# A two-scan encoder block: the jobs beside both scans take other places, and the second scan starts with no tile ahead of it

### What is the reference?

```python
h = rmsnorm(x, norm1_w)
p = h @ w_in                              # 1024 -> r, k, v, wa (decay and rate), g, and b, c, h of a short convolution
ps = p + mu * (0.5 * (p[t-1] + p[t+1]) - p)          # token shift on the r, k, v, wa, g columns
w  = exp(-0.606531 * sigmoid(w0 + tanh(xw) @ w_up))  # per direction, as are a and kd
a  = sigmoid(a0 + xa @ a_up);  kd = k * (1 + (a - 1) * k_a);  kk = normalised (k * k_k)
# per head of 64, a forward and a backward scan over 2048 positions:
state = state * w_t - (state @ kk_t) outer (kk_t * a_t) + v_t outer kd_t;   y_t = state @ r_t
y = groupnorm(y_f + y_b) + bonus_f + bonus_b         # bonus = sum(r * kd * r_k) * v
o = concat(y * (sigmoid(xg) @ g_up), b * conv3(c * h))
x = x + o @ w_out
out = rmsnorm(x + swiglu(rmsnorm(x, norm2_w)))
```

### What was edited?

In the far scan the TensorE order changes in four places: the half tile of slot 2 stands behind the level and not inside it; the transposes of the keys (`turn_k`) stand ahead of the level's products; the scores of the next step, and the second `run_s`, stand behind the level's half tile. The four products for the own backward direction go from slots 13 to 16 into slots 10, 15, 11, 16; their sum (`decay_sums`) moves out of the tail, and their keys and removal go between the tail's two `run_s`. ScalarE's copy of each segment's last tile comes later in its slot.

In the own scan the three slots ahead go, and the same 22 jobs lie in the 24 slots of the four steps; ScalarE does a slot's jobs behind the level's copies; the products for y become `run_y`, behind the level's pair of products; and several VectorE and ScalarE jobs change places. The list of DMA loads of the own phase stays as it was, with five 512 KB weight loads ahead of the three mask loads.

```diff
 # far scan
-                  ((0, 0), (1, 0), (1, 1), (2, 0), (3, 0), (3, 1), (4, 0), (5, 0), (5, 1))]
-        RAW_AT = [HALVES[2 * j + 1][0] + 1 for j in range(NS - 1)] + [13]
+                  ((0, 0), (1, 0), (1, 1), (2, 1), (3, 0), (3, 1), (4, 0), (5, 0), (5, 1))]
+        RAW_AT = [HALVES[2 * j + 1][0] + 1 for j in range(NS - 1)]
-        LORA_AT, NORM_AT, BACK_AT = (4, 7, 5, 8), (6, 9), 13
+        LORA_AT, NORM_AT, BACK_AT = (4, 7, 5, 8), (6, 9), (10, 15, 11, 16)
+        BACK = [0, 2, 1, 3]
...
 # ScalarE
                 if one > FAR:
-                    act.wait_ge(removed, NSEG)
+                    act.wait_ge(removed if n % 2 else summed, NSEG if n % 2 else 2 * NSEG)
...
-                if s == FAR and BACK_AT < i <= BACK_AT + HP:
-                    rates(FAR + 1, i - BACK_AT - 1)
+                if s == FAR and i - 1 in BACK_AT:
+                    rates(FAR + 1, BACK_AT.index(i - 1))
...
-                if s == FAR and i == BACK_AT + HP + 1:
+                if s == FAR and i - 1 == BACK_AT[2]:
                     decay_logits(FAR + 1, slice(0, 4))
+                if s == FAR and i - 1 == BACK_AT[3]:
                     mixed_rates(FAR + 1)
...
                         if k:
                             run_x(k - 1, 0)
+                        last_tile(slot)
                         turn_v(k)
...
 # VectorE
-                if s == FAR and i == BACK_AT + HP + 1:
+                if s == FAR and i - 1 == BACK_AT[1]:
                     decay_sums(FAR + 1, 0)
-                    mixed_keys(FAR + 1)
-                    removal(FAR + 1)
...
             correct(NSTEP - 1)
-            floors_of(AHEAD + LV * NSTEP)
             beside(AHEAD + LV * NSTEP)
-            for x in range(2):
-                run_s(NSTEP - 1, x)
+            run_s(NSTEP - 1, 0)
+            mixed_keys(FAR + 1)
+            removal(FAR + 1)
+            run_s(NSTEP - 1, 1)
...
 # TensorE
                     level_x(k, l)
-                    if more and l == 4:
-                        scores(k + 1)
                     if k and l == 1:
                         run_u(k - 1, 0)
                     if k and l == 2:
                         run_s(k - 1, 0)
+                    if l == 2:
+                        turn_k(k)
                     if k and l == 3:
                         run_x(k - 1, 1)
+                    beside(slot, 0)
+                    if more and l == 4:
+                        scores(k + 1)
                     if k and l == 5:
                         run_s(k - 1, 1)
-                    beside(slot, 0)
                     level_g(k, l)
                     level_v(k, l)
-                    if l == 2:
-                        turn_k(k)
                     if k and l == 4:
                         run_u(k - 1, 1)
                     beside(slot, 1)
...
 # own scan
-    plan = [[("c", 0), ("h", 0), ("b", 0)],
-            [("c", 1), ("h", 1), ("b", 1), ("c", 2), ("h", 2), ("b", 2)],
-            [("g", 0), ("g", 1), ("bonus", 0), None, ("c", 3), ("h", 3)],
-            [("b", 3), ("gate", 0), ("gate", 1), ("gate", 2), ("gate", 3), ("bonus", 1)],
-            [("bonus", 2), ("bonus", 3), None, None, None, None]]
-    AHEAD = len(plan[0])
+    plan = [[("c", 0), ("h", 0), ("b", 0), ("c", 1), ("h", 1), ("b", 1)],
+            [("c", 2), ("h", 2), ("b", 2), ("g", 0), ("g", 1), ("bonus", 0)],
+            [("c", 3), ("h", 3), ("b", 3), ("gate", 0), ("gate", 1), ("gate", 2)],
+            [("gate", 3), ("bonus", 1), ("bonus", 2), ("bonus", 3), None, None]]
...
 # ScalarE
-            for slot in range(AHEAD):
-                beside(slot)
             for k in range(NSTEP):
                 more = k + 1 < NSTEP
                 for l in range(LV):
-                    beside(AHEAD + LV * k + l)
                     level(k, l)
                     if k and l == 0:
                         run_x(k - 1)
                     if k and l == 1:
                         run_u(k - 1)
                     if more and l == 1:
+                        decays(k + 1)
                         turn_vk(k)
-                        decays(k + 1)
                     if more and l == 2:
                         turn_b(k)
+                    beside(LV * k + l)
...
 # VectorE
             raised(0)
-            split_w(0)
             dve.wait_ge(const_in, 16 * len(consts))
-            split_w(1)
             scores_b(0)
             high_n(0)
-            beside(0)
-            scores_k(0)
             level(0, 0)
-            beside(1)
-            beside(2)
+            split_w(0)
+            split_w(1)
...
                     if k and l == 0:
                         residual(k - 1)
+                        correct(k - 1)
                     if l == 0:
-                        low_n(k)
-                    if k and l == 0:
-                        correct(k - 1)
+                        scores_k(k)
                     if l:
                         level(k, l)
-                    if more and l == 1:
+                    if l == 1:
+                        low_n(k)
+                    if more and l == 2:
                         decayed(k + 1)
...
 # TensorE
             scores_b(0)
-            beside(0, 0)
-            beside(0, 1)
             scores_k(0)
-            for slot in range(1, AHEAD):
-                beside(slot, 0)
-                beside(slot, 1)
...
                     level_x(k, l)
+                    if more and l == 4:
+                        scores_b(k + 1)
                     if k and l == 1:
                         run_u(k - 1)
-                    beside(slot, 0)
                     if k and l == 2:
                         run_s(k - 1)
+                    beside(slot, 0)
                     level_g(k, l)
                     level_v(k, l)
                     if more and l == 1:
                         turn_vk(k)
                     if more and l == 2:
                         turn_b(k)
+                    if k and l == 2:
+                        run_y(k - 1)
                     beside(slot, 1)
-                    if more and l == 3:
-                        scores_b(k + 1)
-                    if more and l == 4:
+                    if more and l == 5:
                         scores_k(k + 1)
```

More of the change, by code:

```diff
@@ L337, in phase_far @@
             "k_used sg_done kd_mixed sq_done floored unit_done sm_done sm_read ready")
-        removed, logged = sc.sems("removed logged")
+        removed, logged, summed = sc.sems("removed logged summed")
         exps, decayed_done, raised_done = sc.sems("exps decayed raised")
@@ L365, in small_index @@
             if one == FAR + 1:
-                return 6 * NSEG + n
+                return 6 * NSEG + BACK.index(n)
             return 6 * one + SMALL.index((kind, n))
         HALVES = [(at + LV * step, gap) for step in range(PER_SEG) for at, gap in
-                  ((0, 0), (1, 0), (1, 1), (2, 0), (3, 0), (3, 1), (4, 0), (5, 0), (5, 1))]
-        RAW_AT = [HALVES[2 * j + 1][0] + 1 for j in range(NS - 1)] + [13]
+                  ((0, 0), (1, 0), (1, 1), (2, 1), (3, 0), (3, 1), (4, 0), (5, 0), (5, 1))]
+        RAW_AT = [HALVES[2 * j + 1][0] + 1 for j in range(NS - 1)]
         SHIFT_AT = (2, 4, 4, 6, 7, 8, 10, 12, 13)
         SMALL = [("lora", 0), ("lora", 2), ("norm", 0), ("lora", 1), ("lora", 3), ("norm", 1)]
-        LORA_AT, NORM_AT, BACK_AT = (4, 7, 5, 8), (6, 9), 13
+        LORA_AT, NORM_AT, BACK_AT = (4, 7, 5, 8), (6, 9), (10, 15, 11, 16)
+        BACK = [0, 2, 1, 3]
         TANH_AT, SQUARE_AT, SCAN_AT, MIX_AT = 3, (5, 5, 7, 8), (6, 7), 10
-        SPLIT_AT, SPLIT_LO_AT, LOG_AT, ROOT_AT, KEYS_AT = 5, 9, 11, 12, 13
+        SPLIT_AT, SPLIT_LO_AT, LOG_AT, ROOT_AT, LAST_AT, KEYS_AT = 5, 9, 11, 12, 12, 13
         LAST_SLOT = {s: KEYS_AT + 1 if s < FAR else 18 for s in range(NSEG)}
@@ L482, in mixed_rates, with projected, last_tile @@
                 ins.then_inc(kd_mixed, 1)
+            def projected(s, j):
+                n = NS * s + j
+                act.wait_ge(proj_done, n + 1)
+                after(act, raw_free, n - NR + 1)
+                nc.scalar.activation(raw[n % NR][:, :], proj[n % 2][:, 0:SEGW], ACT.Copy, scale=1 / WS)
+                name, h = (SHARED + EXTRA)[j]
+                if name == "wa":
+                    after(act, xwa_lo_done, s)
+                    dst, mu = wa[:, :], MU_WA
+                elif name == "k":
+                    after(act, k_used, s)
+                    dst, mu = K[:, h, :], h * NPC + MU_K
+                elif name == "r":
+                    dst, mu = own_t[:, O_R, h, :], h * NPC + MU_R
+                else:
+                    dst, mu = dest(F_V, s)[:, h, :], h * NPC + MU_V
+                copy(dst, proj[n % 2][:, 1:OWN + 1], raw_full, rest[:, mu:mu + 1])
+            def last_tile(slot):
+                for s, i in pieces(slot):
+                    if i == LAST_AT:
+                        projected(s, NS - 1)
             def early(s, i):
@@ L486, in early @@
```

(46 more changed lines are left out.)

### Where does the old version spend its time?

One profiled execution on the slowest core, in us unless ns is written; L12 is line 12 of the kernel. 1 busy time (PEld: TensorE's weight loads), 2 busy tenths in 40 slices (PEclk: granted clock), 3 DMA queues, 4 the chain that ended last, 5 costly groups with the idle time before them and its releaser, 6 DMA issues. The chain is left out here.

```text
span 934.0 us, 33137 instructions; the slowest of 8 cores (924.5 to 934.0 us)
## 1 busy us (share of the span) xinstructions
PE 811.2 (87%) x14872; PEld 650.8 (70%) x14872; DVE 611.7 (65%) x982; ACT 571.6 (61%) x1056; POOL 1.8 (0%) x15
## 2 busy tenths in 40 slices
PE   2557979999989989999999857998978789999996
PEld 2555757877878777778877646787766377777774
DVE  3975467777777767786877656656553856555554
ACT  6846657777777777877878733644434654444442
POOL 0000000000000000000000000000000000000000
PEclk9768989999999999999999878999998979999999
DMA  8982101001010010100003006310203576555521
GB/s 257 331 236 94 58 2 60 4 14 48 4 60 3 15 48 3 59 5 14 4 3 93 3 2 199 113 48 2 93 4 113 182 253 220 204 203 203 204 91 46
DMA packets 20092, 83.93 MB, mean 90 GB/s; under 512 B 3136, under 2 KB 3776, under 8 KB 15600
## 3 DMA queue, kind: packets, MB, share of 16 engines
q1 hardware_dynamic: 19952, 81.82, 26.4%
HBM read 74.42 MB, written 7.39 MB: 88 GB/s over the span
## 5 line engine op out<-in xcount | busy, mean ns | idle before, releaser
L899 PE MATMUL far_proj<-all_hT,far_w_hi 128*128 128x258 f16 x1216 | 217.4, 280 | 16.5 <-DVE far_w_lo L824 8.6
L899 PE MATMUL far_proj<-all_hT,far_w_lo 128*128 128x258 f16 x608 | 169.0, 278 | 0.7 <-issue 0.7
L899 PEld LDWEIGHTS far_proj<-all_hT,far_w_hi 128*128 128x128 f16 x1216 | 110.1, 99 | 41.1 <-DVE far_w_lo L824 8.8
L445 ACT ACTIVATE far_GV<-far_pg 128x512 f16<-128x512 f32 x154 | 84.5, 597 | 88.0 <-PE far_pg L277 88.0
L809 DVE TENSOR_TENSOR far_X<-far_pg,far_maskL 128x512 f16<-128x512 f32 x70 | 48.3, 690 | 52.4 <-PE far_pg L277 51.3
L899 PEld LDWEIGHTS far_proj<-all_hT,far_w_lo 128*128 128x128 f16 x608 | 59.9, 98 | 10.1
L2108 ACT ACTIVATE ffn_sig<-ffn_g 128x256 f32<-128x256 f32 x22 | 8.5, 385 | 72.4 <-PE ffn_u L2172 72.4
L1247 ACT ACTIVATE own_GV<-own_pg 128x512 f16<-128x512 f32 x44 | 24.1, 595 | 44.2 <-PE own_pg L277 44.2
L253 PE MATMUL n_t<-n_ident,n_xn 128*128 128x128 f32 (+1 forms) x136 | 25.7, 375 | 28.5 <-DVE n_xn L223 16.4
L277 PEld LDWEIGHTS far_pg<-far_GV,far_Nh 64*64 64x64 f16 x1344 | 34.4, 109 | 19.6 <-issue 18.1
L277 PE MATMUL far_pg<-far_GV,far_Nh 64*64 64x64 f16 x1344 | 43.5, 196 | 3.5 <-issue 3.0
(11 more groups left out here) (324 smaller groups left out, 2276.0 us busy)
## 6 DMA issues: line engine op xcount, KB each, us to landing
all_arrays<-w_in SPq DMA_DIRECT2D x23, 512.0 KB, 6.6
n_x<-x SPq DMA_DIRECT2D x16, 512.0 KB, 7.9
all_ffn_st_gu<-w_gu SPq DMA_DIRECT2D x8, 1024.0 KB, 5.2
all_arrays<-w_gu SPq DMA_DIRECT2D x7, 1024.0 KB, 5.4
ffn_st_gu<-w_gu SPq DMA_DIRECT2D x7, 1024.0 KB, 5.2
s_hT<-n_hT SPq DMA_DIRECT2D x6, 1032.0 KB, 8.6
all_hT<-s_hT SPq DMA_DIRECT2D x6, 1032.0 KB, 6.3
all_ffn_st_d<-w_down SPq DMA_DIRECT2D x8, 512.0 KB, 5.9
```

The costliest lines, as they stand in the source:

```text
L445: nc.scalar.activation(dst, src, ACT.Copy, scale=scale).then_inc(sem, 1)
L899: ins = nc.tensor.matmul(proj[n % 2][:, 0:SEGW], w[:, place, k, :], hT[s % 2][:, h, k, :], start=(k == 0 and t == 0), stop=(k == KT - 1 an ...
```

### What were the times without the change?

| stretch of the slowest core (us from the start) | length | TensorE busy | VectorE busy | ScalarE busy | TensorE's granted clock |
|---|---|---|---|---|---|
| 450 to 490, far scan | 40.00 | 39.14 | 29.92 | 30.89 | 1.00 |
| 543.7 to 563.6, tail of the far scan, start of the own phase | 19.90 | 6.41 | 12.43 | 6.43 | 0.62 |
| 563.6 to 581.2, own phase up to its first level | 17.60 | 14.32 | 10.47 | 5.95 | 0.85 |
| 581.2 to 610 | 28.80 | 27.18 | 19.47 | 16.26 | 1.00 |
| 610 to 640 | 30.00 | 26.68 | 20.34 | 17.48 | 1.00 |
| 640 to 670 | 30.00 | 28.83 | 14.54 | 11.44 | 0.94 |
| 670 to 690 | 20.00 | 15.63 | 14.25 | 6.90 | 1.00 |
| 690 to 712.5, end of the own scan | 22.50 | 16.74 | 5.24 | 5.54 | 0.85 |
| profiled execution, span | 934.0 | 811.2 | 611.7 | 571.6 | |

### Faster or slower?

Run time stayed within half a per cent, up by 0.34%.

The changed kernel takes 941.48 us (median of 6 runs) and the kernel before 937.83 us beside it: a ratio of 1.0034, 95% interval 1.0018 to 1.0050. It is slower by 0.34%, where 926 us was forecast. The profiled execution took 940.26 us, that of before 935.79. In one of the two later sessions the chip was so often disturbed that no ratio came out of it; its two kernels are judged by the lengths of stages alone.

The account below looks back on a forecast made before the run. TensorE was taken to bound both scans, so only idle time could go: 6 us in the far scan, 2.5 in the tail and about 5 in the own scan, rounded down to 11 us, giving 926 us, range 918 to 934.

Parts of the forecast that it names:

- what the own steps would cost: Own scan: three tiles, 8.1 us, now inside the steps, where fillers take back perhaps 6 us of 16 us TensorE idle time.
- three tiles of 2.7 us: Own scan: the tiles formerly ahead of the first level; two take 5.41 us, so all three were counted as 8.1 us.
- the copies ahead of the jobs: Own steps: with the three tiles and the gates moved behind, claimed to fill perhaps 6 us of TensorE's idle time.
- The head: Own scan before its first level: that level was to start near 573.8 and not 581.2, 7.4 us earlier.
- the sum had 2.5 us: Own scan: VectorE, released at about 571.3, needs 1.2 + 0.7 + 0.4 us for the first masks; first level near 573.8.
- rounded down by 2.5 us for the clock: Whole kernel: 6 + 2.5 + 5 taken as 11 us, as the clock falls when TensorE waits for the masks.
- 6 us were counted for the far scan: Far scan: 6 of 8.8 us of TensorE waits gained by placing the waited-for work behind a half tile.
- the two waits of 5.3 and 3.5 us: Far scan: TensorE waiting for the copy of Z before the second run_s and of the turned keys before the scores.
- VectorE's next matrix: Far scan: a later score pushes it, so only 6 of the 8.8 us were counted.
- 2.5 us were counted for the tail: Tail: gain from VectorE's sum leaving, keys and removal going between the two run_s, and ScalarE's rates no longer delaying the state's copy.
- The other side that was named: Rival: split-weight waits in the first own step, 0.8 us in each of 14 far steps, tiles paid fully; about 943 us; slower 0.05.

### Why was the prediction wrong?

**The main cause.** In the own scan ScalarE does its jobs of a slot behind the level's two copies and no longer ahead of them (a slot is one level: products on TensorE, a mask on VectorE, copies on ScalarE), and that alone makes the own steps longer by more than the rest of the change gains. Put back alone in the changed kernel, it took the steps from 141.6 to 130.7 us and the kernel from 1.0034 to 0.9956 of the time before. Made alone in the kernel before, it took the steps from 125.3 to 141.7 us. The mechanism: VectorE's jobs of a slot need ScalarE's (the upper half of the split weights, the copied bank), and VectorE's next mask stands behind those jobs. While ScalarE did its jobs first, VectorE did its own in the time in which TensorE worked on the level. Behind the copies they come when the level is over, so VectorE is idle, then busy just when the next mask is due, and TensorE waits: 18.1 us for the mask in place of 10.1. In one slot of the changed kernel VectorE stood idle for 5.02 us ahead of the lower half of a weight, and the mask queued behind it started 1.7 us after TensorE's product was ready. The Trainium skill ("PSUM — Partial Sum Buffer", section "Engine vs sequencer instructions") says that ScalarE and VectorE take their queues strictly first in, first out. The trace agrees: the mask did not pass the waiting job.

**The step that failed: what the own steps would cost.** The prediction put three tiles of 2.7 us, 8.1 us, into the steps and counted 6 us back, from idle time filled and from "the copies ahead of the jobs". That is +2.1 us; the steps grew by 16.3. It read the new ScalarE order as a gain, since the copies release TensorE, and did not follow who waits for the jobs. TensorE's idle time in the steps was to shrink by 6 us; on the slowest cores it grew from 14.6 to 19.9. The order accounts for 10.9 of the 16.3 us. With it put back the steps are 130.7 - 125.3 = 5.4 us longer for 8.1 us of tiles. The filling of idle time was therefore real, but its size is not settled: with the three tiles back ahead as well the steps took 128.1 us, so that the tiles alone added 2.6 us (5.5 filled, near the 6 counted), and the other 2.8 us go with the other new orders or with the lower clock of that execution.

**The head was oversized.** It was to start 7.4 us earlier. It started 5.6 us earlier in the mean of the cores, measured from the own phase's first scores. Of the 1.8 us that lack, 1.0 is the reference: the slowest core's head was 17.6 us before, the mean 16.6. The wait for the masks stayed as foreseen. But from the masks' arrival to the first level the sum had 2.5 us, for VectorE's work alone, and it took 4.65 on the slowest core. The second scores, which TensorE does between the first mask and the first level, were left out of it. They run behind 5.9 us of idle TensorE at the lower of its two clock levels and took 3.46 us; in the kernel before they took 1.96 us on six of eight cores. The forecast rounded down by 2.5 us for the clock, and here the clock is worth 1.5 us; the work of the second scores itself had no term. The Trainium skill ("TensorE: Matmul & The Clock Gate", section "Wait — 56ns, not 53.3ns?") gives the start-to-start time of matmuls as columns divided by 1.2 GHz at the lower level, and as columns divided by 2.4 GHz plus about 2.5 ns at the higher, a factor of two at most. 3.46 to 1.96 is 1.8, which agrees.

**The far scan and its tail came out near the forecast.** 6 us were counted for the far scan and 4.5 came. Of the two waits of 5.3 and 3.5 us all but 0.6 went; the wait for the level's copies rose from 0.4 to 3.1 us and that for the solution's copy from 2.5 to 5.1. That new waits would take back part of the gain was foreseen, but on VectorE's next matrix, where they came from ScalarE's copies. 2.5 us were counted for the tail and 2.9 came. With the whole own scan put back and only this part changed, the kernel took 0.9924 of the time before, 7.1 us less.

**The other side that was named.** The prediction gave 943 us as its strongest danger, close to the 941.48 measured, but by another way, so that the closeness is luck: the first own step without its head start, and new waits in 14 far steps. The far steps got shorter. In the own scan, waits for split weights did come, but in the first three of the four steps and not in the first alone, together with waits for copied banks in all four, and from ScalarE's order: with the three tiles back in front and the late jobs kept, the kernel was slower still, 1.0107. That the change would be slower had a chance of 0.05 in the forecast, too little for a part of the change (the order inside a level of three engines) that the sum had not followed.

### What carries over to other kernels?

When one engine's job moves behind another in its queue, follow the engine that consumes the job: if that engine has critical work queued behind the wait, the job belongs to the critical path although its own engine is idle more than half the time (ScalarE was busy for 57.6 of the 140.1 us of the changed steps). In a loop with a tight chain over several engines the side jobs go into the stretch where the chain is elsewhere; here that is ahead of the copies, while TensorE works, and the two kernels in which only this order was moved differ by 11 and 16 us over 24 slots. A stage that gets shorter and one that gets longer can hide each other in the total, so cut the span at the same instructions in both traces before judging a change that does many things.

### What did the hardware show that was not expected?

Some stages have a far more stable length than the kernel, others do not. In the kernel before, the own steps took 124.2 to 125.7 us on the eight cores, and 123.6 to 125.5 in the kernel with only the far scan changed; the tail took 18.6 us on all eight, while the span went from 924.5 to 934.0. There an effect of a few us can be read from one execution where the total needs many. The far scan's length went from 415.4 to 421.7 us over the cores of one execution. In the changed kernel the own steps fall into two groups: 140.1 to 140.6 us on the five cores that had a granted clock of 0.95 or 0.96 in them, and 143.4 to 143.7 on the three that had 0.92.

Idle time of TensorE in the head is paid twice. In the changed kernel on core 1 TensorE waited 5.7 us for the first scores, which took 3.68 us, and 5.9 us for the second, which took 3.46. On all eight cores the second took 3.26 to 3.68 us, behind 2.9 to 5.9 us of idle time. In the kernel before, with a tile between the two, the second took 1.96 us on six cores, behind up to 2.8 us of idle time, and 3.30 and 3.60 on the two where 4.16 and 3.14 us of idle time stood ahead. Of the three tiles' 8.1 us taken out of the head only 5.6 us came back. The first tile had stood mostly in the wait for the masks, where it cost little. The two behind took 5.4 us.
